# Single projection matmuls between the level products, a quarter of the wide convolution on GpSimd, and another order from the router to the first expert

### Which function is being tuned?

```python
hn = rms_norm(h)
proj = hn @ w_in                       # q, k, v, alpha, beta, out-gate, GLU
# branch A: short causal conv + SiLU on q/k/v, chunked gated delta rule:
#   a triangular system per chunk and head is solved, then u, w, o, state
y_a = (rms_norm(o) * silu(go)) @ w_dn_out
# branch B: GLU, causal depthwise convolution of width 31 over 512 channels
u = causal_depthwise_conv(u, conv_dw_w) + conv_dw_b
y_b = silu(layer_norm(u)) @ w_conv_out + b_conv_out
gates = sigmoid(hn @ w_merge + b_merge)
h = h + (gates[:, :D] * y_a + gates[:, D:] * y_b) @ w_out
logits = rms_norm(h) @ w_router + b_router      # 32 experts, top 4, softmax
# each expert: gate_up 1024 -> 2048, clamped SwiGLU, down 1024 -> 1024
out = rms_norm(h + moe(rms_norm(h)))
```

### Which lines change?

- Every solved unit is waited for by itself, and a single matmul of a projection stands after two small products, where a whole projection (eight matmuls) stood.
- VectorE computes three of the four channel groups of the wide convolution, tap by tap, each tap waiting for its own group alone; GpSimd computes the fourth, with two operations for a tap (multiply, add), 61 operations in a chain.
- The sums for decay and beta stand between the matmuls of the first three value projections.
- The router's slots and the first gather are done for each half of the tokens; counts, transposed one-hot and gate weights move behind the first quarter of the first gate_up and behind all of it; the warming matmuls are fewer and wider.
- The last block's two scatters move behind its gate_up, on both sides of its first transposes; ScalarE's last copy moves behind the branch.

```diff
+            pool.wait_ge(s_ga, CT)
+            c = CT - 1
+            for j in range(WIDE):
+                w = dwc[:, j * CT + c:j * CT + c + 1]
+                src = uT[:, c, j:j + TOK]
+                if j == 0:
+                    ins = pool.tensor_scalar(ucT[:, c, :], src, w, cols[:, C_DWB + c:C_DWB + c + 1], ALU.mult, ALU.add)
+                else:
+                    link(pool.tensor_scalar(scr3[:, 0, :], src, w, None, ALU.mult))
+                    ins = pool.tensor_tensor(ucT[:, c, :], ucT[:, c, :], scr3[:, 0, :], ALU.add)
+                if j == WIDE - 1:
+                    ins.then_inc(s_uc, 1)
+                else:
+                    link(ins)
+
...
+            def decay_sum(u):
+
+                n, c0 = UNITS[u]
+
+                def part(k):
+                    last = mm(pb[7][0:n, 2 * H * u:2 * H * (u + 1)], hnT[:, k, c0:c0 + n], wab[:, k, :], k == 0, k == KT - 1)
+                    if k == KT - 1:
+                        last.then_inc(s_abm, 1)
+                return part
+
             for i in range(V0, GB0):
-                project(i)
+                project(i, decay_sum(i - V0) if i < V0 + 3 else lambda k: None)
...
-            nxt = [MG0]
+            nxt, step_k = [MG0], [0]
+
+            def fill_one(until=N_PROJ - 5):
+
+                i, k = nxt[0], step_k[0]
+                if i >= until:
+                    return
+                if k == 0:
+                    freed(i - PROJ_BANKS)
+                    wait_mixw(pe, i // 4)
+                _, w = mix_group(i // 4)
+                last = mm(pb[i % PROJ_BANKS][:, 0:TOK], w[:, k, (i % 4) * P:(i % 4 + 1) * P], hnT[:, k, META:SEQ], k == 0, k == KT - 1)
+                if k == KT - 1:
+                    last.then_inc(s_proj, 1)
+                    nxt[0] += 1
+                step_k[0] = (k + 1) % KT
 
             def fill(count, until=N_PROJ - 5):
-                for _ in range(count):
-                    if nxt[0] < until:
-                        project(nxt[0])
-                        nxt[0] += 1
+                for _ in range(count * KT):
+                    fill_one(until)
 
             pe.wait_ge(s_atv, 5)
             nx = 0
+            solved_at = {u: u + 1 for u in range(3)}
             solved = 3
             for l in range(N_LVL):
-                pe.wait_ge(s_lyv, solved)
                 for u in lvl_units[l]:
                     n, _ = UNITS[u]
+                    pe.wait_ge(s_lyv, solved_at[u])
                     for h in range(H):
                         last = mm(small_at(u, "x")[:, h, 0:n // 2], aT[0:n, u, h, 0:n], half(inv[0:n, u, h, 0:n], l, 0))
+                        if h % 2 == 1:
+                            fill_one()
                     last.then_inc(s_lx, 1)
-                fill(1)
                 for u in lvl_units[l]:
                     n, _ = UNITS[u]
                     nx += 1
...
                     if l > 0 and 4 << l <= n:
                         for h in range(H):
                             mm(small_at(u, "y")[:, h, 0:n // 2], invT[0:n, u, h, 0:n], half(xlv[0:n, u, h, 0:n], l, 0))
+                            if h % 2 == 1:
+                                fill_one()
                     for h in range(H):
                         last = mm(small_at(u, "yt")[:, h, 0:n // 2], xlv[0:n, u, h, 0:n], half(invT[0:n, u, h, 0:n], l, 1))
+                        if h == 1:
+                            fill_one()
                     last.then_inc(s_ly, 1)
-                solved += len(lvl_units[l])
-                if l % 2 == 0:
-                    fill(1)
+                    fill_one()
+                    solved += 1
+                    solved_at[u] = solved
             fill(N_PROJ)
...
+            def slots(t):
+
+                pe.wait_ge(s_msk, 2 * t + 1)
+                last = mm(pb[3][:, t * E:(t + 1) * E], tri[:, :], msk[:, t, :], True, t == 0)
+                if t == 1:
+                    last = mm(pb[3][:, E:2 * E], ones[:, :], msk[:, 0, :], False, True)
+                last.then_inc(s_pos, 1)
+
+            def first_gather(t):
+
+                wait(pe, MAIN, "oh", 0, t + 1)
+                for k in range(KT):
+                    last = mm(pb[4][:, k * SLOTS:(k + 1) * SLOTS], natural(acc[:, t, :])[:, k // 2, k % 2, :], oh[:, t, :],
+                              t == 0 and k == 0, t == NT - 1 and k == KT - 1)
+                if t == NT - 1:
+                    last.then_inc(m_ga, 1)
+
             logits(1, range(4))
-            keep_warm(1, P, 3)
             turn_router(1, range(4, KT))
-            keep_warm(3, P, 5)
+            slots(0)
+            keep_warm(1, 2 * P, 5)
             pe.wait_ge(s_hv, KT // 2 + 4)
             pe.wait_ge(s_r6, 2)
             logits(1, range(4, KT))
-            keep_warm(7, P, 5)
-
-            pe.wait_ge(s_msk, 2)
-            mm(pb[0][:, 0:E], tri[:, :], msk[:, 0, :])
-            mm(pb[0][:, E:2 * E], tri[:, :], msk[:, 1, :], True, False)
-            mm(pb[0][:, E:2 * E], ones[:, :], msk[:, 0, :], False, True).then_inc(s_pos, 1)
+            first_gather(0)
+            keep_warm(1, 2 * P, 5)
+            slots(1)
             for t in range(NT):
-                last = mm(pb[3][0:E, 0:P], msk[:, t, :], ones[:, :], t == 0, t == NT - 1)
+                last = mm(pb[7][0:E, 0:P], msk[:, t, :], ones[:, :], t == 0, t == NT - 1)
             last.then_inc(s_pos, 1)
-            keep_warm(2, P, 5)
+            keep_warm(1, 2 * P, 5)
+            first_gather(1)
...
-            def gate_up(S, n, p, src):
+            def gate_up(S, n, p, src, between={}):
                 wait(pe, S, "xg", n)
                 for q in range(KT // 2):
+                    if q in between:
+                        between[q]()
...
-                gate_up(MAIN, n, p, xg)
+                gate_up(MAIN, n, p, xg, {1: counts_and_weights} if n == 0 else {})
+                if n == 0:
+                    turn_gates()
                 if n > 0:
                     pe.wait_ge(m_ye, n)
                     scatter(MAIN, n - 1, 0)
...
-                    if q == KT // 2 - 1:
-                        scatter(S, n - 1, 0)
-                        scatter(S, n - 1, 1)
...
+                pe.wait_ge(m_ye, n)
+                scatter(S, n - 1, 0)
                 turn_gu(S, n)
+                scatter(S, n - 1, 1)
...
+            def counts_and_weights():
+
+                pe.wait_ge(s_nov, 1)
+                mm(pb[6][:, 0:E], nov[:, 2, :], ident[0:E, 0:E])
+                mm(pb[6][:, E:2 * E], nov[:, 2, :], tri[0:E, 0:E]).then_inc(s_ov, 1)
+                turn_pt(MAIN, 0)
+
+            def turn_gates():
+
+                pe.wait_ge(s_gt, 2)
                 for t in range(NT):
-                    last = mm(pb[4][:, k * SLOTS:(k + 1) * SLOTS], natural(acc[:, t, :])[:, k // 2, k % 2, :], oh[:, t, :], t == 0, t == NT - 1)
-            last.then_inc(m_ga, 1)
-            pe.wait_ge(s_nov, 1)
-            mm(pb[6][:, 0:E], nov[:, 2, :], ident[0:E, 0:E])
-            mm(pb[6][:, E:2 * E], nov[:, 2, :], tri[0:E, 0:E]).then_inc(s_ov, 1)
-            turn_pt(MAIN, 0)
-            pe.wait_ge(s_gt, 2)
-            for t in range(NT):
-                for i in range(4):
-                    last = mm(pb[2][i * E:(i + 1) * E, t * P:(t + 1) * P], gat[:, t, :], ident[:, :])
-            last.then_inc(s_gtt, 1)
-            pe.wait_ge(s_gtv, 1)
-            pe.wait_ge(m_ptc, 1)
+                    for i in range(4):
+                        last = mm(pb[2][i * E:(i + 1) * E, t * P:(t + 1) * P], gat[:, t, :], ident[:, :])
+                last.then_inc(s_gtt, 1)
...
+            tap_done = [0] * (CT - 1)
+
+            def wide_tap(count=1):
 
                 for _ in range(count):
-                    j = tapat[0]
+                    j, c = divmod(tapat[0], CT - 1)
                     if j == WIDE:
                         return
                     tapat[0] += 1
                     if j:
-                        settle()
+                        v.wait_ge(dve, tap_done[c])
                     else:
                         v.wait_ge(s_ga, CT)
-                    for c in range(CT):
-                        w = dwc[:, j * CT + c:j * CT + c + 1]
-                        src = uT[:, c, j:j + TOK]
-                        if j == 0:
-                            ins = V.tensor_scalar(ucT[:, c, :], src, w, cols[:, C_DWB + c:C_DWB + c + 1], ALU.mult, ALU.add)
-                        else:
-                            ins = V.scalar_tensor_tensor(out=ucT[:, c, :], in0=src, scalar=w, in1=ucT[:, c, :], op0=ALU.mult, op1=ALU.add)
-                        if j == WIDE - 1:
-                            ins.then_inc(s_uc, 1)
-                        else:
-                            step(ins)
+                    w = dwc[:, j * CT + c:j * CT + c + 1]
+                    src = uT[:, c, j:j + TOK]
+                    if j == 0:
```

(104 more changed lines are left out.)

### What does the profiler show before the change?

The page is one execution under the profiler, slowest core; times in us unless marked ns, Lnnn a source line. Parts: engine busy times, 40 slices in busy tenths (PEclk is TensorE's granted clock), DMA queues, the critical chain, the costliest instruction groups (busy, mean ns, idle before and its releaser), DMA issues.

```text
span 1246.2 us, 14179 instructions
## 1 busy us (share of the span) xinstructions
PE 1212.3 (97%) x5896; PEld 575.5 (46%) x5896; DVE 394.0 (32%) x924; ACT 161.1 (13%) x301; POOL 7.6 (1%) x27
## 2 busy tenths in 40 slices
PE   8999999999999999999999999999999999999996
PEld 6887888875633333333333333333333333333332
DVE  2584788342512221112222112222111122211112
ACT  2231200310110101001101001110100101010001
POOL 2000000000000000000000000000000000000000
PEclk8989999999999999999999999999999999999999
DMA  6313111189799999999999999999999999999995
GB/s 189 135 68 135 69 69 68 68 316 423 275 428 428 427 428 427 428 428 427 427 427 428 427 429 429 426 428 428 428 427 428 427 427 428 426 428 427 427 427 226
DMA packets 45778, 436.39 MB, mean 350 GB/s; under 512 B 6137, under 2 KB 6490, under 8 KB 20842
## 3 DMA queue, kind: packets, MB, share of 16 engines
q1 hardware_dynamic: 45570, 435.31, 83.7%
q10 hardware_dynamic: 136, 0.10, 0.1%
HBM read 434.35 MB, written 1.05 MB: 349 GB/s over the span
## 4 chain that ended last, share of the span: by engine, by line
PE 88%; DMA 8%; DVE 3%; ACT 1%; issue 0%; DVEq 0%; SPq 0%; ACTq 0%
PE psum L777 82%; DMA ring<-in_w_gate_up 7%; PE psum L1112 2%; PE psum L1083 1%; PE psum L1089 1%; DMA acc<-in_x 0%; PE psum L798 0%; DVE ring L1433 0%; DVE ring L1504 0%; DVE ring L1365 0%; ACT ring L556 0%; DVE acc L1692 0%; DVE ring L1361 0%; PE psum L833 0%; PE psum L1036 0%
## 5 line engine op out<-in xcount | busy, mean ns | idle before, releaser
L777 PE MATMUL psum<-ring 128*64 128x512 f32 (+8 forms) x4872 | 1043.1, 525 | 19.0 <-DMA ring<-in_w_gate_up 8.1
L777 PEld LDWEIGHTS psum<-ring 128*64 128x64 f32 (+4 forms) x4872 | 471.6, 155 | 542.5 <-issue 482.4
L1629 DVE COPY ring<-psum 128x512 f32<-128x512 f32 x33 | 22.8, 691 | 514.3 <-PE psum L777 514.3
L705 ACT ACTIVATE ring<-psum 128x512 f32<-128x512 f32 x33 | 19.7, 598 | 389.9 <-PE psum L777 389.9
L1624 DVE TENSOR_TENSOR ring<-psum,gain 128x512 f32<-128x512 f32 x32 | 22.1, 692 | 144.3 <-PE psum L1083 144.3
L777 PE MATMUL psum<-acc,early 128*64 128x512 f32 x256 | 62.0, 605 | 0.0
L1433 DVE SCALAR_TENSOR_TENSOR ring<-ring,early 128x256 f32<-128x256 f32 x120 | 50.1, 478 | 0.8
L728 ACT ACTIVATE ring<-psum 128x512 f32<-128x512 f32 x32 | 19.1, 597 | 238.6 <-PE psum L777 238.6
L1637 DVE TENSOR_TENSOR ring<-psum,tabE 128x512 f32<-128x512 f32 x60 | 38.6, 686 | 28.4 <-PE psum L1112 28.4
L1112 PEld LDWEIGHTS psum<-ident,ring 128*128 128x128 f32 x264 | 28.3, 141 | 26.0 <-issue 24.3
L724 ACT ACTIVATE ring<-ring 128x512 f32<-128x512 f32 x32 | 20.2, 631 | 143.2 <-DVE ring L1640 143.2
(11 more groups left out here) (229 smaller groups left out, 409.4 us busy)
## 6 DMA issues: line engine op xcount, KB each, us to landing
ring<-in_w_gate_up SPq DMA_DIRECT2D x127, 2048.0 KB, 31.5
ring<-in_w_down SPq DMA_DIRECT2D x63, 2048.0 KB, 30.6
ring<-in_w_in SPq DMA_DIRECT2D x6, 2048.0 KB, 8.9
ring<-in_w_merge SPq DMA_DIRECT2D x4, 2048.0 KB, 8.0
ring<-in_w_out SPq DMA_DIRECT2D x2, 2048.0 KB, 13.4
ring<-in_w_conv_out SPq DMA_DIRECT2D x1, 2048.0 KB, 7.8
ring<-in_w_dn_out SPq DMA_DIRECT2D x1, 2048.0 KB, 8.2
ring<-in_w_gate_up SPq DMA_DIRECT2D x2, 1024.0 KB, 44.0
```

Of the source, the lines that this page charges most:

```text
L705: nc.scalar.activation(gu_s[:, 0:512].rearrange("p (four c) -> p four c", c=P), pb[0].rearrange("p (c four) -> p four c", c=P), ACT.Copy). ...
L777: return nc.tensor.matmul(o, l, r, start=a, stop=z, **kw)
L1629: V.tensor_copy(gu_s[:, 512:1024].rearrange("p (four c) -> p four c", c=P), pb[1].rearrange("p (c four) -> p four c", c=P)).then_inc(S["ev ...
```

### What were the times without the change?

| | before |
|---|---|
| median of 3 runs (lowest to highest) | 1243.54 us (1243.2 to 1245.02) |
| the profiled execution's own time | 1247.88 us |
| its span | 1246.2 us |
| busy: TensorE, VectorE, ScalarE, GpSimd | 1212.3, 394.0, 161.1, 7.6 us |
| mean granted TensorE clock | 0.987 |
| HBM traffic, 400 to 1200 us | 428 GB/s |
| chain that ended last: TensorE, DMA, VectorE | 88%, 8%, 3% |

### What happened to the run time?

The kernel needs nearly the same time, 0.48% more.

| | before | after |
|---|---|---|
| median of 3 runs (lowest to highest) | 1243.54 us (1243.2 to 1245.02) | 1251.56 us (1251.04 to 1252.33) |
| ratio to before, 95% interval | | 1.0048, 1.0025 to 1.0071 |
| the profiled execution's own time | 1247.88 us | 1251.56 us |
| its span | 1246.2 us | 1249.8 us |

The account below looks back on a forecast made before the run. TensorE was taken to bound the kernel up to about 330 us, then the expert weights' stream, then TensorE's closing chain. Mixer 4, router 2 and end 1 us gave 1243.5 - 7 = 1236.5 us, range 1230 to 1243.

Parts of the forecast that it names:

- projections put singly between the small products should keep TensorE steadier: Mixer's level products, 155 to 211 us: steadier TensorE wins back 4 us of 8.1 us idle time and lost clock.
- The rival: Level products: VectorE's taps and GpSimd's operations contend in SBUF, 22 us onto VectorE, about 1247.5 us; slower was given 0.08.
- The router's 2 us: Router: half the first gather ahead of the second tile's choice, gate weights' turn behind the first gate-up; 2 us won.
- The end's 1 us: Closing chain: the last block's scatter goes into the 1.46 us gap before the down products; 1 us won.
- GpSimd's price: Wide convolution's fourth group: 61 GpSimd operations at 1.4 us each, 88 us in all, starting some 100 us before needed.

### Why was the prediction wrong?

1236.5 us were forecast, 7 us under before, from 4 us in the mixer, 2 at the router and 1 at the end. Measured were 1251.56 us against 1243.54, 8 us over it; in ten later runs of the changed kernel, beside 19 of the one before, 1249.78 us against 1245.58, 4.2 us over it (ratio 1.0037, 1.0018 to 1.0056).

**The main cause: two waits of TensorE in the mixer's level products, and the half clock behind them.** In the profile after, TensorE waited 1.6 us at 149 us, because VectorE was late with the out-gate product that frees the PSUM bank of the next projection, and 3.1 us at about 220 us, where no projection was left to fill the last level. Behind each wait the granted clock was 0.50 for some 10 us, about 5 us lost each time. From VectorE's first update of the levels to the layer norm's mean the kernel took 102.4 us, where it had taken 94.2. TensorE's idle time and lost clock there were 3.3 + 5.1 us before and 4.7 + 10.2 after: 6.5 of the 8.2 us.

With only the first wait taken away (the last out-gate product ahead of eight taps in the first level) the kernel took 1244.92 us, 4.9 us under the changed kernel run beside it and even with before; the wait at the end and the half clock behind it were still there. With sixteen of the projections' single matmuls held back for the last level and the wait behind it, the wait at the end was gone, 1.1 us of waiting was left at about 150 us, and the clock stayed 1.00: 1236.1 us, beside 1245.09 us for the kernel before, and 89.5 us for the stretch of the levels. With both edits together it took 1238.17 us.

The other 1.7 us of the stretch are the price of the mixing itself, an estimate: less idle time and lost clock the stretch took 85.8 us before and 85.5 with the old loop put back, and 87.5 to 88.1 us in the six profiled executions with single matmuls between the small products.

**The step that failed is "projections put singly between the small products should keep TensorE steadier", with its 4 us.** Instead of giving 4 us back, the stretch of the levels took 8.2 us more. TensorE is steadier in the middle of the loop (clock 1.00 and no idle time from 185 to 211 us, where 0.87 and 1.1 us stood) but not at its two ends: at the start VectorE's late product holds the next bank, at the end the projections have run out. The diff could have told it: 11 projections of eight matmuls are 88, and the new places take 12 + 18 + 18 + 16 + 12 + 12 = 88 in the first six levels, so that nothing was left for the seventh, in which TensorE has nothing but VectorE's last updates to wait for. Before, the seventh level had two whole projections. Putting the old loop back alone, all else of the change kept, gave 1245.04 us, the time of before. That the kernel with sixteen matmuls held back comes to 1236.1 us, close to the forecast, is chance: against the run with the old loop its loop alone is worth 8.9 us where 4 were forecast, and the other parts of the change, forecast at 3 us, are not shown to be worth anything (3.4 us at the most).

**One term was left out.** The sums for decay and beta between the value projections had no price in the forecast. From the first of these projections to the decay rows the kernel took 52.2 us after, at a clock of 1.00 (52.56 to 104.75), and 53.5 before (53.98 to 107.49), of which 3.4 were lost clock: at most 2.1 us more at the same clock, an estimate. All the variants carry this price; what the mixing saves is the fall of the clock at the block of sums, where that happens.

**The rival was half right.** It said that VectorE's taps and GpSimd's operations hold each other up in SBUF, by 22 us of VectorE's time, for 1247.5 us. They do: from 135 to 148 us, with GpSimd at work, VectorE's taps took 654 ns, with all groups on VectorE 455 ns in that stretch. The Trainium skill (SBUF — State Buffer, Who interferes with whom) says that a VectorE instruction with two SBUF inputs contends with a GpSimd instruction that reads SBUF; the trace agrees. But the cost did not come as VectorE's busy time, which fell from 394.0 to 384.4 us. It came as a delay of 2 us on the one operation that freed TensorE's next bank (the out-gate product), and through that as the first stall. With the fourth group back on VectorE the kernel took 1245.58 us, ratio 1.0012, and the first stall was gone.

**The router's 2 us were there and were partly spent.** The first gate-up started 2.7 us earlier against the mixer's end, but the counts and the gate weights that were moved behind it cost 1.4 us within the first expert, and the queue that feeds the experts idled in part from 360 to 364 us (287 GB/s, 438 before). **The end's 1 us** came in another place: the move of the last block's scatters won 0.3 us at most (the down products start 4.6 us later than before, the second expert's stream 4.9), 0.6 us was lost ahead of the last scatter, and from its start on the kernel needed 8.4 us (1241.42 to 1249.8) where it had needed 10.0 (1236.25 to 1246.2).

**GpSimd's price** was put at 1.4 us for an operation, and 0.98 and 0.82 us were measured: it was done at 165 us, and the sums over the convolution began at 235.7 us.

What stays open: whether a quarter of the convolution on GpSimd is worth anything once the matmuls are held back; that kernel with all four groups on VectorE was not tried. Nor was a kernel timed without the mixed sums, or with the router's or the end's part alone. And in two traces of the changed kernel the same first wait of 1.55 us cost 5 us of clock once and nothing the other time; no run here shows what decides it.

### What carries over to other kernels?

Work that fills an engine's gaps is a stock: count where it runs out, and keep some for the last dependent step, where the engine would wait longest. Price a wait of TensorE with the clock behind it; here 1.6 us of waiting cost up to 5 us of clock on top. When work moves from VectorE to GpSimd, look not at VectorE's busy time but at the operations that another engine waits for, since these are delayed by every slowed operation ahead of them in the queue.

### What did the runs show of the hardware?

- TensorE's granted clock fell to 0.50, its lower level of 1.2 GHz, for about 10 us behind waits of 1.6 us (149 us) and 3.1 us (220 us), and in the kernel before it fell behind waits of 1.0 us at 159 and 185 us (0.74 and 0.50 in the slices behind them). It is no fixed price: a third wait of 1.0 us before, at 210 us, cost no clock, nor did the first wait, again 1.55 us, in the second execution of the changed kernel. The Trainium skill (TensorE: Matmul & The Clock Gate, HAM oscillation — how this bites in real kernels) describes how a wait between groups of matmuls puts TensorE back to its lower clock; the traces agree for the waits behind which the clock fell, and show others behind which it did not.
- The clock also fell without any wait: in the kernel before, TensorE ran a block of 48 matmuls of 8 columns from about 70 us on, busy without a gap, and the clock was 0.65 and 0.50 in the slices from 72 to 80 us. In the seven profiled executions in which these matmuls stood between projections, it was 1.00 there.
- The changed kernel was spread over 1245.3 to 1253.15 us in ten runs, with a mean granted clock of 0.993 in the fastest and 0.986 in the slowest, and the kernel before over 1242.09 to 1249.68 us in 23. With the matmuls held back seven runs lay within 1235.48 to 1241.29 us, with the out-gate product moved as well five within 1237.1 to 1239.13.
- A multiply by a column on GpSimd (128x256, one SBUF input) took 0.92 us at its fastest, longer than the add with two inputs (0.72 us).
- Mixing single 128x256 matmuls among the small products did not save TensorE time by itself. Less idle time and lost clock, the stretch of the levels took 102.4 - 4.7 - 10.2 = 87.5 us after and 94.2 - 3.3 - 5.1 = 85.8 us before, an estimate from the sums above: 1.7 us more for the same products.
